# First cache gather in the key/value stage, its stores awaited later, output-projection weights requested in the sample attention

## The edit

The first sequence's gather moves from `stage_compress` into the GpSimd stream of `stage_kv`, behind the computation of the row indices, into a buffer `Z0` of its own. The waits for the stores leave the end of `stage_kv`: the key/value stores are awaited in `stage_compress` before the query weights are loaded (into the memory that the stored rows hold), the window copy in `stage_attn_out`. The bias products of the compression stand behind the first four turned groups. The output-projection weights go into the third row buffer of the sample stage, and are requested in that stage once six sequences' values are done. Allocations move accordingly.

```diff
@@ stage_kv
-        hs, rows = s.sb("head_sums", [8, 2, NT]), s.sb("rows", [P, 3, 3 * 512])
+        hs, rows = s.sb("head_sums", [8, 2, NT]), K.wq_or_rows[:, :].rearrange("p (t n) -> p t n", t=3)
...
                 nc.gpsimd.iota(part[:, :], pattern=[[0, 1]], base=0, channel_multiplier=1).then_inc(part_made, 1)
+                pool.wait_ge(idx_made, 1)
+                nc.gpsimd.indirect_dma_start(K.Z0[:, :], None, cache,
+                                             bass.IndirectOffsetOnAxis(K.idx[:, 0:1], 0)).then_inc(K.zc_in[0], 16)
...
-                sp.wait_ge(out, 16 * (5 + NB))
-                sp.wait_ge(win_out, 16)
...
-                nc.vector.tensor_tensor(K.idx[:, :], K.idx[:, :], part[:, :].to_broadcast([P, NB]), ALU.add)
+                nc.vector.tensor_tensor(K.idx[:, :], K.idx[:, :], part[:, :].to_broadcast([P, NB]), ALU.add).then_inc(idx_made, 1)
@@ stage_compress
-        Z = s.sb("rows", [P, 2, RW])
+        second_rows = s.sb("rows", [P, RW])
+        Z = [K.Z0, second_rows]
...
-                for b in range(NB):
+                for b in range(1, NB):
...
             def _(sp):
+                sp.wait_ge(K.kv_out, 16 * (5 + NB))
                 for k in range(DC // 2):
                     load_query(sp, io, k, K.wq[:, k], K.wq_in)
...
-                pe.wait_ge(biased, 1)
-                for x in range(2):
-                    for i in range(PAIRS):
-                        last = nc.tensor.matmul(bank[7][:, 2 * x:2 * x + 2], ...)
-                last.then_inc(setup, 1)
+                def biases():
+                    ...                   # the same products
...
                 for i in range(8):
                     turn(0, i)
+                    if i == 3:
+                        biases()
...
# ScalarE and VectorE: their parts of the bias stand behind rows(0, ...) and rows(0)
@@ stage_sample
-        third = s.sb("rows_c", [P, RW])
-        Z = [K.Z[:, 0], K.Z[:, 1], third[:, :]]
+        Z = [K.Z[:, 0], K.Z[:, 1], K.third[:, :]]
+        wo = w_o_view(K)                  # K.third seen as [P, 8, 1024]
...
+                sp.wait_ge(pv, NB - NB % NZ)
+                for gp in range(2):
+                    for g2 in range(2):
+                        lo = 512 * gp + 256 * g2
+                        sp.dma_start(wo[HD * g2:HD * g2 + HD, 4 * gp:4 * gp + 4, :],
+                                     io["w_o"][0, lo:lo + 256, :].rearrange("(i d) n -> d i n", d=HD)).then_inc(K.wo_in[gp], 16)
@@ stage_attn_out
-        wo = s.sb("wo", [P, DC, D])
+        wo = w_o_view(K)
...
             def _(sp):
-                for gp in range(2):
-                    for g2 in range(2):
-                        lo = 512 * gp + 256 * g2
-                        sp.dma_start(wo[...], io["w_o"][0, lo:lo + 256, :]...).then_inc(w_in[gp], 16)
+                sp.wait_ge(K.win_out, 16)
```

More of the change, by code:

```diff
@@ L1278, in stage_kv @@
             "products", "copied", "squared", "sums", "rooted", "inverted", "spread", "normed"))
-        turned, rows_ev, out, win_out = s.sem("turned"), s.sem("rows_copied"), s.sem("kv_out"), s.sem("win_out")
+        turned, rows_ev, out, win_out = s.sem("turned"), s.sem("rows_copied"), K.kv_out, K.win_out
         ks = (4, 5, 8, 9)
         part, part_made, part_low, idx_step = s.sb("part", [P, 1], I32), s.sem("part_made"), s.sem("part_low"), s.sem("idx_scaled")
+        idx_made = s.sem("idx_made")
+        cache = io["cache_cmp_kv"].rearrange("n (q s) x g d -> (n q) (s x g d)", s=SUB)
         def ahead(sp):
@@ L1422, in stage_compress @@
         bank = [s.bank(f"b{i}") for i in range(8)]
-        z_in = [s.sem(f"rows_in{i}") for i in range(2)]
+        z_in = K.zc_in
         zp_in = s.sem("prompt_rows_in")
@@ L1434, in _ @@
             def _(pool):
-                for b in range(NB):
+                for b in range(1, NB):
                     if b >= 2:
                         pool.wait_ge(turned, 16 * (b - 1))
-                    nc.gpsimd.indirect_dma_start(Z[:, b % 2, :], None, cache,
+                    nc.gpsimd.indirect_dma_start(Z[b % 2][:, :], None, cache,
                                                  bass.IndirectOffsetOnAxis(K.idx[:, b:b + 1], 0)).then_inc(z_in[b % 2], 16)
@@ L1445, in _ @@
                 sp.wait_ge(turned, 16 * (NB - 1))
-                sp.dma_start(Z[0:NSUB_P, NB % 2, :],
+                sp.dma_start(Z[NB % 2][0:NSUB_P, :],
                              io["cmp_kv_prompt"][0].rearrange("(n s) x g d -> n (s x g d)", s=SUB)).then_inc(zp_in, 16)
@@ L1452, in _ @@
                 nc.tensor.transpose(bank[6][:, 0:2 * SUB], per[:, :], G.ident[0:2 * SUB, 0:2 * SUB]).then_inc(setup, 1)
-                pe.wait_ge(biased, 1)
-                for x in range(2):
-                    for i in range(PAIRS):
-                        last = nc.tensor.matmul(bank[7][:, 2 * x:2 * x + 2], w1[:, x, i].rearrange("p j h -> p (j h)"),
-                                                pet[:, x, :, i], start=(i == 0), stop=(i == PAIRS - 1))
-                last.then_inc(setup, 1)
+                def biases():
+                    pe.wait_ge(biased, 1)
+                    for x in range(2):
+                        for i in range(PAIRS):
+                            last = nc.tensor.matmul(bank[7][:, 2 * x:2 * x + 2], w1[:, x, i].rearrange("p j h -> p (j h)"),
+                                                    pet[:, x, :, i], start=(i == 0), stop=(i == PAIRS - 1))
+                    last.then_inc(setup, 1)
                 def second(u):
@@ L1500, in turn @@
                         col = 512 * (2 * i + q // 2) + 256 * x + P * (q % 2)
-                        last = nc.tensor.transpose(bank[k % 4][:, P * q:P * q + m], Z[0:m, b % 2, col:col + P],
+                        last = nc.tensor.transpose(bank[k % 4][:, P * q:P * q + m], Z[b % 2][0:m, col:col + P],
                                                    G.ident[0:m, 0:m])
@@ L1544, in _ @@
                 nc.scalar.copy(pet[:, :, :, :].rearrange("p x j i -> p (x j i)"), bank[6][:, 0:2 * SUB]).then_inc(biased, 1)
-                act.wait_ge(setup, 2)
-                nc.scalar.copy(bias[0:HD, :], bank[7][HD:P, 1:4:2]).then_inc(half_bias, 1)
                 def second(u):
@@ L1598, in _ @@
                     rows(0, i)
+                act.wait_ge(setup, 2)
+                nc.scalar.copy(bias[0:HD, :], bank[7][HD:P, 1:4:2]).then_inc(half_bias, 1)
                 for u in range(2 * NSEQ + 1):
@@ L1615, in _ @@
                 nc.vector.memset(K.kc[:, NB, :, NCMP_P:NSUB_P], 0.0)
[L1616 to L1619, removed]
                 def add_halves(u):
@@ L1652, in _ @@
                 rows(0)
+                dve.wait_ge(half_bias, 1)
+                nc.vector.tensor_tensor(bias[0:HD, :], bias[0:HD, :], bank[7][0:HD, 0:4:2], ALU.add).then_inc(biased, 1)
+                dve.wait_ge(biased, 2)
+                nc.vector.tensor_copy(bias[HD:P, :], bias[0:HD, :]).then_inc(biased, 1)
                 for u in range(2 * NSEQ):
@@ L1966, in turn_groups, with w_o_view @@
     return table
+def w_o_view(K):
+    return K.third[:, :].rearrange("p (k n) -> p k n", n=D)
 def stage_sample(nc, G, K, Q, io):
@@ L2430, in _, with stage_attn_out @@
                 outputs(DC - 1)
-def stage_attn_out(nc, G, Q, io):
+def stage_attn_out(nc, G, K, Q, io):
     with Scope(nc, "aout") as s:
-        wo = s.sb("wo", [P, DC, D])
+        wo = w_o_view(K)
         bank = [s.bank(f"b{i}") for i in range(8)]
-        w_in, mm, ev = [s.sem(f"w_in{i}") for i in range(2)], s.sem("products"), s.sem("added")
+        w_in, mm, ev = K.wo_in, s.sem("products"), s.sem("added")
         with nc.Block() as block:
@@ L2441, in _ @@
             def _(sp):
-                for gp in range(2):
-                    for g2 in range(2):
-                        lo = 512 * gp + 256 * g2
-                        sp.dma_start(wo[HD * g2:HD * g2 + HD, 4 * gp:4 * gp + 4, :],
-                                     io["w_o"][0, lo:lo + 256, :].rearrange("(i d) n -> d i n", d=HD)).then_inc(w_in[gp], 16)
+                sp.wait_ge(K.win_out, 16)
             @block.tensor
@@ L3261, in build @@
                 K, Q = Bag(), Bag()
+                K.win_out = n.sem("win_out")
                 K.vn, K.kt = n.sb("v_rows", [P, 3, 2, 2 * P]), n.sb("k_t", [P, 4, NT])
@@ L3268, in build @@
                     K.kc, K.vc = c.sb("k_cmp", [P, NSEQ, 2, P]), c.sb("v_cmp", [P, NSEQ, 2 * P])
-                    K.wq, K.wq_in = c.sb("w_q", [P, DC // 2, DC, P]), c.sem("w_q_in")
+                    K.wq_or_rows, K.wq_in = c.sb("w_q", [P, 3 * 3 * 512]), c.sem("w_q_in")
+                    K.wq = K.wq_or_rows[:, 0:DC // 2 * DC * P].rearrange("p (k j n) -> p k j n", k=DC // 2, j=DC)
                     with Scope(nc, "cw") as w:
@@ L3272, in build @@
                         K.zeroed, K.cmp_in = w.sem("zeroed"), w.sem("compress_weights_in")
```

(4 more changed lines are left out.)

## The program it belongs to

```python
cmp_s, slc_s, win_s = shared_kv_rows(hs, kv_norm_g, w_kv, k_norm_g)
kc_s, vc_s = sample_compressed_kv(cache_cmp_kv, page_table, cmp_s, k_norm_g[0], cmp_pe, cmp_w1, cmp_w2)
win_all_s = jnp.concatenate([state_win_kv, win_s], axis=1)     # returned: its last 512 rows

def sample_compressed_kv(cache_cmp_kv, page_table, ...):
    past = cache_cmp_kv[pt_row]           # per sequence: 16 pages of 128 rows
    ...                                   # 32-row blocks, stride 16: silu((rows + pe) @ w1) @ w2

def merge_branches(gates, o_cmp, o_slc, o_win, w_o):
    o = gates[0] * o_cmp + gates[1] * o_slc + gates[2] * o_win
    return o.reshape(B, T, N_HEADS * HEAD_DIM) @ w_o
```

## Baseline

| | |
|---|---|
| time, 3 runs | 2464.02 us median (2457.55 to 2468.63) |
| span of the profiled execution | 2459.5 us (the page gives the span only, no separate time of that execution) |
| TensorE busy (products / weight loads) | 2081.2 us, 85% / 1683.7 us, 68% |
| VectorE, ScalarE, GpSimd busy | 1497.1 us, 1100.9 us, 74.8 us |
| DMA | 448.00 MB, mean 182 GB/s |
| granted TensorE clock, mean | 0.890 of full speed |

### One profiled run, no edit

One profiled execution on the slowest core, in us unless ns is written; L12 is line 12 of the kernel. 1 busy time (PEld: TensorE's weight loads), 2 busy tenths in 40 slices (PEclk: granted clock), 3 DMA queues, 4 the chain that ended last, 5 costly groups with the idle time before them and its releaser, 6 DMA issues. The chain is left out here.

```text
span 2459.5 us, 30045 instructions
## 1 busy us (share of the span) xinstructions
PE 2081.2 (85%) x11680; PEld 1683.7 (68%) x11681; DVE 1497.1 (61%) x2086; ACT 1100.9 (45%) x1672; POOL 74.8 (3%) x110
## 2 busy tenths in 40 slices
PE   6975788756999886998976688659999999999997
PEld 3753678754999764555664466447888888888886
DVE  5124799853444213775226555148888988888885
ACT  3113122211333114776124444036777767767773
POOL 4000000000000000000010000000000000000000
PEclk8986798858999897998856698869999999999999
DMA  5100100022554436440112184469999999999992
GB/s 197 69 0 9 39 1 1 1 109 69 171 168 144 144 147 249 169 173 15 32 50 88 32 321 197 101 210 341 359 356 363 360 355 368 353 360 365 354 358 88
DMA packets 291220, 448.00 MB, mean 182 GB/s; under 512 B 41880, under 2 KB 254088, under 8 KB 288626
## 3 DMA queue, kind: packets, MB, share of 16 engines
q1 hardware_dynamic: 287324, 374.61, 45.2%
q0 software_dynamic: 3456, 71.30, 7.0%
q10 hardware_dynamic: 294, 0.11, 0.0%
HBM read 438.53 MB, written 14.85 MB: 184 GB/s over the span
## 5 line engine op out<-in xcount | busy, mean ns | idle before, releaser
L2850 DVE TENSOR_TENSOR moe.w_gate_up_lo<-mw.raw,moe.w_gate_up_hi 128x2048 fp32r<-128x2048 f32 x176 | 402.9, 2290 | 88.1 <-ACT moe.w_gate_up_hi L2793 86.9
L2793 ACT CAST moe.w_gate_up_hi<-mw.raw 128x2048 fp32r<-128x2048 f32 x176 | 337.7, 1920 | 115.7 <-PE moe.b L1121 111.3
L1119 PE MATMUL moe.b<-moe.w_gate_up_hi,moe.x_block_hi 128*128 128x512 f32 x704 | 284.5, 404 | 1.4 <-DVE moe.x_block_lo L2850 1.4
L1121 PE MATMUL moe.b<-moe.w_gate_up_hi,moe.x_block_lo 128*128 128x512 f32 x704 | 276.4, 393 | 0.0
L1120 PE MATMUL moe.b<-moe.w_gate_up_lo,moe.x_block_hi 128*128 128x512 f32 x704 | 275.9, 392 | 0.0
L2850 DVE TENSOR_TENSOR moe.w_down_lo<-mw.raw,moe.w_down_hi 128x2048 fp32r<-128x2048 f32 x88 | 201.3, 2288 | 14.0 <-ACT moe.w_down_hi L2799 13.9
L2799 ACT CAST moe.w_down_hi<-mw.raw 128x2048 fp32r<-128x2048 f32 x88 | 168.3, 1913 | 46.7 <-PE moe.b L1121 45.3
L1534 DVE COPY cmp.rows_t<-cmp.b 64x256 f32<-64x256 f32 (+1 forms) x288 | 114.1, 396 | 73.9 <-PE cmp.b L1501 70.4
L1119 PEld LDWEIGHTS moe.b<-moe.w_gate_up_hi,moe.x_block_hi 128*128 128x128 f32 x704 | 133.3, 189 | 29.7 <-DVE moe.x_block_lo L2850 1.8
L1121 PEld LDWEIGHTS moe.b<-moe.w_gate_up_hi,moe.x_block_lo 128*128 128x128 f32 x704 | 133.1, 189 | 28.6
L1120 PEld LDWEIGHTS moe.b<-moe.w_gate_up_lo,moe.x_block_hi 128*128 128x128 f32 x704 | 133.4, 190 | 28.0
(11 more groups left out here) (579 smaller groups left out, 3943.9 us busy)
## 6 DMA issues: line engine op xcount, KB each, us to landing
mw.raw<-in_moe_w_gate SPq DMA_DIRECT2D x176, 512.0 KB, 6.1
mw.raw<-in_moe_w_up SPq DMA_DIRECT2D x176, 512.0 KB, 8.1
mw.raw<-in_moe_w_down SPq DMA_DIRECT2D x176, 512.0 KB, 6.9
rin.w_rkv<-in_rw_w_rkv SPq DMA_DIRECT2D x3, 4096.0 KB, 16.8
ffn.w<-in_ffn_w_gate SPq DMA_DIRECT2D x11, 1024.0 KB, 5.2
ffn.w<-in_ffn_w_up SPq DMA_DIRECT2D x11, 1024.0 KB, 7.5
ffn.w<-in_ffn_w_down SPq DMA_DIRECT2D x10, 1024.0 KB, 6.9
out_win_kv_sample<-in_state_win_kv SPq DMA_DIRECT2D x1, 8128.0 KB
```

The costliest lines, as they stand in the source:

```text
L1119: nc.tensor.matmul(out, w_hi, x_hi, start=start, stop=False)
L1121: return nc.tensor.matmul(out, w_lo, x_hi, start=False, stop=stop)
L2793: nc.scalar.copy(wgu_hi[:, h % 3], raw_gu(t, x)).then_inc(gu_high, 1)
L2850: return nc.vector.tensor_tensor(out, x, high, ALU.subtract)
```

## A guess before measuring

TensorE was taken to set the pace, standing still at two places for transfers requested too late. Compression's 12 us and the projection's 13.5 us made 25 us in total: 2464 becomes 2439 us, range 2429 to 2452.

## Measured

New time over old: 0.9893, so faster.

The changed kernel took 2434.68 us (median of 4 runs, 2433.53 to 2435.71) against 2460.78 us for the kernel before: a ratio of 0.9893, 95% interval 0.9876 to 0.991, so 26 us or 1.1% faster. In a second measurement the ratio was 0.9902 (0.9886 to 0.9918). The profiled execution took 2433.53 us, its span is 2431.7 us.

What follows compares the result with a forecast made beforehand.

Steps and rivals of the forecast that it cites:

- The projection's wait: Output projection: weights requested at 1543.62, products start at 1556.72; 13.1 us between, 13.5 us gained with perhaps 1 us of clock.
- The request two rounds of the sample stage ahead: Sample stage: projection weights requested after the sixth sequence, two rounds of about 15 us ahead, against a transfer of 13 us.
- The wait for the first gather: Start of compression: with rows gathered early in the key/value stage, nearly all of TensorE's 10.97 us of idling goes.
- The second gather: Compression: should land at about 945 us, as the first did before; the second sequence is wanted at about 950.
- The clock: Start of compression: with no idle gap the turns should reach the upper clock level sooner, giving back some 2 us.
- the bias products: Start of compression: these products, before the change in front of the first turns, were said to cost 6.99 us either way.
- the crowding: Key/value stage: the early gather shares the DMA engines with the end of the weights, costing 0 to 4 us, say 1.5.
- The end of the waits for the stores: End of the key/value stage: no longer waiting there for the stores gives little, 0.5 to 1 us.
- the expert stage gives nothing back: Expert stage: it loads its weights only after the projection, so it shifts as a whole and gives back none of the gain.
- where 12 was forecast: Start of compression: summed gain of 12 us from gather wait, store waits and clock, less the early gather's cost to key/value weights.

## Review

### Why the prediction was right

The kernel became 26 us faster (2434.7 against 2460.8 us, where 25 us, from 2464 to 2439, had been forecast) because TensorE no longer waits for two transfers of 4 MB that were requested only when they were needed. In front of the output projection the step from the last operation of the sample stage to the first product fell from 13.9 to 0.5 us; requesting those weights early, alone, made the kernel 13.5 us faster, which shows this half. At the start of compression the stretch to the first weight product fell from 28.5 to 13.3 us; 6.8 us of that were paid back earlier, in the key/value products. This half is read from the traces before and after: no run put the gather, or the new place of the bias products, back by itself.

Point by point:

- The projection's wait was put at 13.1 us and 13.5 with a little clock: 13.4 at the place. The request two rounds of the sample stage ahead was early enough; the weights were there when that stage ended, and with the load put back late the step was 13.4 us again.
- The wait for the first gather at the start of compression was put at nearly 10.97 us: it is gone whole, the first turn follows the position rows at once. The second gather, expected to be in time as well, was issued at 934.10 and landed 13.9 us later, 10 us before TensorE reached its rows at 958.11.
- The clock was put at some 2 us, on the turns (transposes of the gathered rows), and gave more in another place: the stretch from the start of compression to the first weight product is 15.2 us shorter, 4.2 more than the wait alone. The turns gave nothing, 7.3 us for the first 32 against 6.2 before. Most of the 4.2 us is in the bias products, 6.99 to 3.74 us, which the prediction said would cost the same either way: they now stand behind four groups of turns, and the granted clock was 0.96 during them where it had been 0.50.
- The mis-sized term is the crowding, the delay that the early gather causes the key/value weights: "0 to 4 us, say 1.5", and it was 6.8 us in this trace (some 3 us in one of the five traces with the gather at that place). The prediction gives no working for its bound. With the gather held until the weights were there the stretch was 56.98 us instead of 63.71 (56.89 before the change), which shows that the gather is the cause. What cost the time was not a share of the bytes: the weights were in but for five packets of 6 KB at 852 us, and each of those waited for a packet of the gather, of 32.8 KB and 1.23 us.
- The end of the waits for the stores was put at 0.5 to 1 us: 1.05 us in the stretch where they stood, and 1.0 and 1.1 with them put back.
- That the expert stage gives nothing back held: from the projection's first product to the end it is 902.8 us before and 902.1 after.

So compression gave 10.2 us with its payback where 12 was forecast: the clock gave some 2 us more than its term, the crowding took 5 more. With the projection's 13.4 the two places make 23.6 us in these traces. That the gain came out within some 1 us of the 25 forecast is partly luck: some 2.6 us of the traced gain is a sample stage that met fewer slow rounds in that one run; the traces of the same kernel differ by 1.5 us there, and nothing shows it to be part of the change. Open is why the kernel with the store waits put back took 2445.2 us against 2436.1 on one chip when its traces give the waits only 1.1 us at their place; part of the 26 us may hang on them in a way that the traces do not show.

### What to carry to other kernels

A load that a stage requests at its own start costs its whole landing time when nothing else is there to do; look for such loads behind each stage boundary, and find a buffer that is already dead in the stage before. When a load moves earlier, look at what lands there already, and at the packets of both: here five small packets of a load that was nearly in, each behind a large one of the new load, cost 6.8 us. The place to issue the new load is behind the last transfer that an engine is waiting for, which here was 8 us later and cost nothing at its place. Check a gain of some us at its place in the trace, with marks on the engine that sets the pace, since stages far from it vary by as much from run to run.

### What the runs showed of the hardware

- The granted TensorE clock fell to 0.50, the lower level, in the middle of steadily issued products (10.00 of 10 us busy from 70 to 80 us into the program) in two of eight traces; the first RWKV stage then took 175.0 instead of 167 to 169 us. TensorE had been busy for 9.5 us or more of every 10 since 40 us. The code of that stage is the same in all eight kernels. What made the clock fall is not shown.
- Two queues in flight moved one packet for one packet, not byte for byte: 111 of the gather (32.8 KB each, 94.5% of the DMA time, 3.64 MB) and 111 of the other queue (2.1%, 0.06 MB) from 852 to 861 us. Five packets of 6 KB, the rest of a load of 3.1 MB, so came 1.45 us apart.
